# Late value projections in three parts over eighteen attention steps, first output products one per step, and an early square root

**Trace summary.** One profiled execution on the slowest core, in us unless ns is written; L12 is line 12 of the kernel. 1 busy time (PEld: TensorE's weight loads), 2 busy tenths in 40 slices (PEclk: granted clock), 3 DMA queues, 4 the chain that ended last, 5 costly groups with the idle time before them and its releaser, 6 DMA issues.

```text
span 1696.2 us, 16319 instructions
## 1 busy us (share of the span) xinstructions
PE 1355.1 (80%) x4200; PEld 713.7 (42%) x4200; DVE 1259.7 (74%) x3427; ACT 525.3 (31%) x1626; POOL 605.2 (36%) x524
## 2 busy tenths in 40 slices
PE   7999976888777797999989776767677767777675
PEld 3466654544333464555544332323233323333222
DVE  2102437999678897898988798787878697878875
ACT  2002423444233433544433422222222122222223
POOL 0000013344334332344344555454444344444440
PEclk9999897989898988999999988888888878788888
DMA  8524029999999989999999999999999999999992
GB/s 283 186 77 158 1 72 420 363 419 420 417 419 417 352 328 390 388 404 395 414 420 421 421 420 422 420 421 421 421 421 421 420 417 421 421 421 422 420 417 105
DMA packets 98637, 611.33 MB, mean 360 GB/s; under 512 B 11720, under 2 KB 22088, under 8 KB 28405
## 3 DMA queue, kind: packets, MB, share of 16 engines
q0 software_dynamic: 73728, 536.90, 76.9%
q1 hardware_dynamic: 24820, 73.45, 11.6%
HBM read 607.66 MB, written 6.06 MB: 362 GB/s over the span
## 4 chain that ended last, share of the span: by engine, by line
DMA 36%; PE 26%; DVE 23%; issue 8%; POOL 3%; ACT 3%; SPq 0%; DVEq 0%; POOLq 0%; ACTq 0%
DMA arena<-in_peer_uv,eidx 34%; DVE arena L1631 10%; PE bank L1263 9%; PE bank L975 7%; POOL arena L721 3%; DMA arena<-in_peer_sub_keys 2%; DVE arena L1664 2%; PE bank L973 2%; PE bank L1144 2%; DVE arena L1420 1%; PE bank L1071 1%; PE bank L1033 1%; PE bank L1083 1%; ACT wgt L902 1%; PE bank L987 1%
## 5 line engine op out<-in xcount | busy, mean ns | idle before, releaser
L1263 PE MATMUL bank<-arena 128*128 128x512 f32 x1536 | 818.7, 679 | 221.5 <-ACT arena L910 221.3
L721 POOL DMA_INDIRECT arena<-in_peer_uv,eidx x512 | 603.7, 1179 | 1044.0 <-PE bank L1263 677.6
L1631 DVE CUSTOM_DVE_ANT_0 arena<-arena 128x1024 f32<-128x1024 f32 x512 | 624.8, 1224 | 170.9 <-DMA arena<-in_peer_uv,eidx 161.0
L1263 PEld LDWEIGHTS bank<-arena 128*128 128x128 f32 x1536 | 316.1, 217 | 639.3 <-issue 371.9
L898 ACT ACTIVATE th<-arg 128x2 f32<-128x2 f32 (+1 forms) x192 | 39.0, 203 | 748.4 <-DVE arg L1653 748.2
L733 ACT ACTIVATE arena<-bank 128x256 f32<-128x256 f32 (+6 forms) x176 | 75.3, 435 | 292.1 <-PE bank L975 112.7
L1664 DVE SCALAR_TENSOR_TENSOR arena<-arena,wgt 128x1024 f32<-128x1024 f32 x128 | 164.4, 1284 | 1.8 <-ACT wgt L902 1.6
L902 ACT ACTIVATE wgt<-th,gated 128x1 f32<-128x1 f32 x512 | 163.3, 378 | 6.4
L1144 PEld LDWEIGHTS bank<-arena 128*128 128x128 f32 x768 | 125.0, 204 | 83.3 <-issue 68.8
L1144 PE MATMUL bank<-arena 128*128 128x128 f32 (+1 forms) x768 | 138.3, 323 | 20.2 <-DMA arena<-in_peer_sub_keys 19.5
L910 ACT ACTIVATE arena<-arena,wgt 128x128 f32<-128x128 f32 x384 | 133.2, 394 | 8.2
(11 more groups left out here) (142 smaller groups left out, 998.3 us busy)
## 6 DMA issues: line engine op xcount, KB each, us to landing
arena<-in_peer_w_q SPq DMA_DIRECT2D x24, 1024.0 KB
arena<-in_w_in SPq DMA_DIRECT2D x10, 1024.0 KB, 6.4
arena<-in_peer_uv,eidx POOLq DMA_INDIRECT x512, 20.7
arena<-in_w_out SPq DMA_DIRECT2D x16, 512.0 KB, 13.3
arena<-in_w_out SPq DMA_DIRECT2D x1, 4096.0 KB, 16.2
bias_copies<-bias_rows SPq DMA_DIRECT2D x1, 3840.0 KB
arena<-in_x SPq DMA_DIRECT2D x6, 512.0 KB, 6.3
arena<-in_peer_sub_keys SPq DMA_DIRECT2D x24, 128.0 KB
```

The costliest lines, as they stand in the source:

```text
L721: g.indirect_dma_start(row_at(n, j), None, uv_d, bass.IndirectOffsetOnAxis(eidx[:, slot, j:j + 1], 0)).then_inc(s_landed, 16)
L1263: ins = mm(sum_banks(t)[c][:, :], diag[:, pe_rows(j) % DIAGS, :], row_at(n, j)[:, D + c * 512:D + (c + 1) * 512], start=opens, stop=closes)
L1631: v.tensor_tensor_reduce(r, r, hx[t], 1.0, 0.0, ALU.mult, ALU.add, hdot[:, slot % 2, j:j + 1]).then_inc(s_dot, 1)
```

**Old kernel.**

| what | value |
| --- | --- |
| median of three executions | 1695.97 us |
| the three executions | 1690.74, 1696.01, 1695.97 us |
| profiled execution, its own time | 1697.99 us |
| profiled execution, span of the trace | 1696.2 us |
| busy: PE / DVE / ACT / POOL | 80% / 74% / 31% / 36% of the span |
| mean granted TensorE clock of the core | 0.896 |
| gathers of expert rows | 512 issues, 536.90 MB, 76.9% of 16 DMA engines' span |
| attention of tile 0 on TensorE, from the first score product to the second turn of the mixed heads | 153.94 to 215.13 us of the trace |

**Reference program.**

```python
h = rms_norm(x, norm_mix_g[l])
proj = h @ w_in[l]
dq, dk, dv, nq, kc, vc, ksel, vsel, kwin, vwin, ng = jnp.split(proj, SPLIT_IDX, axis=-1)
o_diff = diff_attention(...)   # 4 heads, two softmax maps each, subtracted; causal, with a bias by distance
o_nsa = nsa_attention(...)     # 8 heads: compressed blocks, selected blocks, window, mixed by gates
x = x + jnp.concatenate([o_diff, o_nsa], axis=-1) @ w_out[l]
x = x + peer_ffn(rms_norm(x, norm_ffn_g[l]), peer_w_q[l], peer_sub_keys[l], peer_u[l], peer_v[l])
...
return rms_norm(x, final_norm_g)
...
def chunk(xc):                 # peer_ffn, 128 positions at a time
    q = (xc @ w_q).reshape(PEER_CHUNK, PEER_HEADS, 2, PEER_DKEY // 2)
    s = jnp.einsum('chpk,hpnk->chpn', q, sub_keys).astype(f32)
    sv, si = lax.top_k(s, PEER_TOPK)
    ...
    h = jax.nn.gelu(jnp.einsum('cd,chkd->chk', xc, u[e]).astype(f32))
    return jnp.einsum('chk,chkd->cd', (gate * h).astype(xc.dtype), v[e])
```

**Modification.** The late jobs are cut into three parts in place of two (slices 0 to 2, 3 to 5, 6 and 7), so that six jobs take 18 steps; the steps at which their banks are copied out, and the step of the gates of tiles 1 to 3 (7 before, 10 after), follow from the number of parts. The eight first output products, two in each of steps 19 to 22 before, go two into step 19 and one into each of steps 20 to 25. Behind the attention ScalarE gets one more square root, of a constant into an unused column, two steps ahead of the one of tile 0's second norm.

```diff
-        LATE_PARTS = (range(0, 4), range(4, KD))
+        LATE_PARTS = (range(0, 3), range(3, 6), range(6, KD))
...
                     for c in range(1 if g == 0 else 0, 2):
                         mix_columns(g, s, c)
+                if g == 0 and s == 1:
+                    act.activation(stat[:, 60:61], eps[:, :], ACT.Sqrt)
                 if g == 0:
                     if s == 3:
                         square_tile(0)
...
-                        if FIRST_OUT <= s < FIRST_OUT + KD // 2:
-                            if s == FIRST_OUT:
-                                pe.wait_ge(s_mixT, 1)
-                                pe.wait_ge(s_wo0, 16)
-                            for c in range(2):
-                                out_product(s - FIRST_OUT, c)
+                        if s == FIRST_OUT:
+                            pe.wait_ge(s_mixT, 1)
+                            pe.wait_ge(s_wo0, 16)
+                        for i in range(KD):
+                            if s == FIRST_OUT + i * 7 // KD:
+                                out_product(i // 2, i % 2)
```

**Predicted.** Tile 0's serial path before the first gathers was taken as the bound, with TensorE the limit in the first twelve steps. 1.5 + 1.8 + 2.0 + 1.3 - 0.5, about 6 us, gave 1690 us, range 1685 to 1697.

**Outcome.** Faster: a run takes 0.62% less time than it did.

| what | before | after |
| --- | --- | --- |
| median of six executions each | 1695.27 us (1690.74 to 1696.01) | 1683.24 us (1681.33 to 1688.58) |
| profiled execution, own time / span | 1697.99 / 1696.2 us | 1685.37 / 1683.6 us |
| mean granted clock of TensorE | 0.896 | 0.902 |

The ratio is 0.9938 (95% interval 0.9921 to 0.9954): 12.0 us faster in the medians, 7.8 to 13.4 us by the interval. That is twice the 6 us forecast, in the forecast direction, and 1.8 us under the low end of the range.

What follows compares the result with a forecast made beforehand.

Steps and rivals of the forecast that it cites:

- Waits: Around ScalarE's two head-norm table loads, TensorE's 1.10 us wait and smaller ones beside it go, about 1.5 us together.
- new wait at step 17: At step 17 TensorE now waits for ScalarE's copy of the last late job, an estimated 0.5 us lost.
- Clock: TensorE's clock stays at 1.0: 1.8 us on the first output products, about 2 us on the attention products between.
- What starts the fall: Behind TensorE's 1.10 us wait for a copy the clock is 0.50; two output products take 3.73 us, not 1.94.
- The early square root: Takes a 1.28 us table load out of the second norm's chain into ScalarE's idle time; 1.3 us in the sum.
- The feared side effect: New wait at step 17 lets the clock fall there or under the output products, about 1702 us; chance of slower 0.08.
- The way to the end: Tile 0's attention, output projection and second norm lie in series; their gain moves the gather stage forward one for one.

**Why the prediction was right in direction and too small.**

The main cause of the outcome is TensorE's clock. Before, the steps of tile 0's attention behind the last late value job held only small attention products (they are called thin steps here); the granted clock fell from 1.0 (2.4 GHz) to 0.5 (1.2 GHz) at about 193 us and was back at about 207 (the first fall), and it was at 0.5 once more from about 217 to 221 us, under the second half of the output products (the second fall). With the late jobs cut into three parts over eighteen steps it is 1.0 in every window from 150 to 240 us, and the first two output products take 1.94 us instead of 3.73. The cut alone made the kernel 9.1 us faster (ratio 0.9944, 0.9926 to 0.9962), of 12.0 us for the whole change (ratio 0.9938, 0.9921 to 0.9954). Of the 10.45 us that the trace of the whole change shows ahead of the second norm, 7.28 are the clock, 1.84 waits and 1.28 a table load.

Point by point, by the stage from the first score product to the transposes of the second norm, 76.45 us before and 66.00 after:

- **Waits.** The prediction let about 1.5 us of waits behind ScalarE's two table loads go and gave 0.5 us back for a new wait at step 17. Waits fell from 2.40 to 0.56 us, and the 0.56 is the new wait: 1.84 us net against 1.0. Right in kind and 0.8 us too small: 1.82 us stood behind the loads, and 0.58 us ahead of the second turn of the mixed heads, which the spread output products cover, was not counted.
- **Clock.** This is the step that failed. The prediction put 3.8 us on it: 1.8 for the first two output products and, by estimate, 2.0 for the attention products around them. It measured 7.28 us: 5.58 in the first fall and 1.70 in the second. The windows of the trace before already held both numbers: 13.7 us at the half level around the first fall, of which 1.8 us were waits of TensorE, give (13.7 - 1.8) / 2 = 5.9 us; 3.4 us at the half level in the second half of the output products give 1.7 us. The prediction priced the one line whose slowness was easiest to see, left most of the rest to a guess, and did not look at the output products behind the attention, where 8.83 us became 7.13.
- **What starts the fall.** The prediction read the low clock as following the wait of 1.10 us for a copy. That is not so: with useless work laid over that wait the clock fell all the same, later, and the time was that of before (ratio 0.9996, 0.9982 to 1.0011); with the table loads removed there was no wait over 0.32 us ahead of the fall, and it came (ratio 0.9985, 0.9973 to 0.9997). In that last trace the fall was half as long as before (6.9 us against 13.7), so it is not excluded that the waits make it longer. With two useless product slices at the end of every thin step the clock was 1.0 throughout, and 6.9 us of added work cost nothing (ratio 0.9994, 0.9975 to 1.0013). That the forecast had the right direction is here in part luck: the late parts fill the thin steps and the waits alike, so the wrong reason and the right one asked for the same change.
- **The early square root.** Forecast 1.3 us, measured 1.28: from the start of the second half of the output products to the transposes the changed kernel is 2.97 us shorter, of which 1.70 are the products; and TensorE's idle time ahead of the transposes went from 1.63 to 0.35 us.
- **The feared side effect.** The prediction named as its strongest risk that the new wait at step 17 lets the clock fall. The wait did come, with 0.56 us, and the clock stayed at 1.0 behind it in both traces of the changed kernel.
- **The way to the end.** The prediction let the end move forward one for one with the stage. The changed kernel's second norm of tile 0 starts 10.2 us earlier on the trace (218.9 against 229.1), and the whole is 12.0 us faster with an interval of 7.8 to 13.4; that holds the 10.4 us, and the 1.6 us between are not told apart from scatter. Two traces of the kernel before with stages of 76.45 and 76.33 us have their second norm of tile 1 at 505.2 and 504.1 us, that of tile 2 at 916.1 and 909.3, and spans of 1696.2 and 1690.5 us. So what parts these two executions arises behind tile 0, mostly between 505 and 916 us, and not, as the prediction held possible, in the clock that the change acts on; for other executions that is not shown.

The spread of the output products is worth the smallest part: against the cut alone, the whole change has a stage 2.23 us shorter, 1.28 of it the table load, which leaves under 1 us. What decides over the second fall is left open: it was in both traces of the kernel before and in the trace with one useless slice a step in which the clock fell, but in none of three other kernels with a first fall, two of which make their output products exactly as before. No run had the second fall without the first.

The Trainium skill, "TensorE: Matmul & The Clock Gate", section "Part 1: The HAM clock gate", says that a monitor sets the clock by how busy the array has recently been, and gives two states, 1.2 and 2.4 GHz. The traces agree on the levels: the same two output products take 1.94 or 3.73 us, and values between them (3.12, 3.43) are of products that a change of the clock cut across. The profile's busy time did not foretell the level: with the table loads removed it read 5.00 of 5.00 us in the window ahead of the fall.

The Trainium skill, "ScalarE: Activation LUTs", section "What ACT_TABLE_LOAD costs", gives a load about 1283 ns and about 1380 ns more for a drain. The load agrees, 1.28 us here; the drain is not seen: the load starts 0.01 us behind a copy, the next activation 0.01 us behind the load, and taking one load out of the chain gave 1.28 us. The measurement decides.

**What to carry to other kernels.**

Price a low clock by windows over the whole stretch, as half of the time at the half level less the waits in it, and look for a second fall behind the first. Work that can go anywhere on TensorE is worth trying in the steps that would otherwise hold only small products, up to the next dense stretch: here it paid twice, in waits (1.84 us net) and in clock (7.28 us). Test a suspected trigger by removing it alone before building on it, and trace a kernel twice before a gain of a few microseconds is read from one execution.

**What the runs showed that was not expected.**

- TensorE's clock fell without a long wait: with the table loads removed there was no wait over 0.32 us ahead of the fall and a busy time of 5.00 of 5.00 us, and the work was attention products alone.
- Useless work can be free: 14 product slices, 6.9 us, left the time unchanged (ratio 0.9994, 0.9975 to 1.0013), as the clock stayed at 1.0 and the waits behind the table loads were covered.
- The same kernel can hold the clock or lose it: one useless slice of 0.49 us a step held it in one execution (stage 72.09 us) and not in another (78.57 us).
- The first fall has no fixed length: it took 13.7 and 13.6 us in the two traces of the kernel before, 10.2 to 10.3 us in those with the late jobs back in two parts, with useless work over the wait and with one slice a step, and 6.9 us with the table loads removed. No run shows what decides it.
